# Twelve first tiles computed contraction-outermost beside the adaLN tiles

## The chip, the cores and the metric

One Trainium2 chip, all 8 cores. Every core runs the same program on its own copy of the inputs and keeps its own 32 tokens of the output. The metric is device time in microseconds (us) of the slowest core. The engines of a core are called PE (TensorE), ACT (ScalarE), DVE (VectorE), POOL (GpSimd) and SP (SyncE, whose queue issues the loads).

## The reference

Two blocks follow one another; the change touches the start of the first alone. In short:

```python
c_act = silu(c)
mod = c_act @ w_ada + b_ada                      # adaLN: 3 * 2048 numbers
shift, scale, gate = split(mod, 3)
h = rms_norm(x, norm1_w) * (1 + scale) + shift   # 256 tokens x 2048
proj = h @ w_in + b_in                           # q k v o z_a i f u b c z_b g_a g_b
h_b = b * causal_conv(c * u, conv_w)
y_b = (h_b * silu(z_b)) @ w_proj_b
```

All of it is in float32. The second block (HGRN2, a gated delta rule, PEER experts by top-k, final norm) is long, but the change leaves its work as it is.

## The kernel before

A weight matrix is cut into **tiles** of 128 output columns: 16 contraction chunks (k) of 128 x 128, 1 MB each, contiguous in memory with 8 KB for each partition. `TILES` lists all of them in the order in which PE takes them; `NO[tag, i]` is the place in it. SP loads tile n into one of five raw slots (`load`, L421 to 428) as soon as the tile that had the slot is done. For exactness on a fast path a float32 weight is cut in two: ACT rounds the tile to fp32r (`prepare`, L857, into one of three `w_hi` buffers) and DVE subtracts to get the rest (L1279, `w_lo`, written over the raw tile). The same is done with the activations (`h_hi`, `h_lo`). A "full" tile is then, for each k, three matmuls with the weights stationary and 256 tokens moving: hi*hi, hi*lo, lo*hi (L486 to L488), 48 in all, which add up in one of four PSUM banks.

The adaLN numbers have one row of activations, so there the weights move. A tile of kind "one" has two matmuls for each k, with the condition's two parts as the stationary operand and `w_hi` or `w_lo` moving (L492, L493, L495); a tile of kind "plain" moves the raw float32 weights past the unsplit condition (L483) and needs neither ACT nor DVE ahead of it. The result lies as a row; ACT copies it out (`take_rows`, L870), PE turns it into a column (`fold`, L522), and ACT adds the bias into `mod` (`take_folded`, L878). A third kind, "summed", is done on DVE.

The list begins with `FIRST_ADA`: 32 adaLN tiles, shift and scale in turn, "one" and "plain" in turn. Meanwhile x is loaded by ACT's queue (2 MB), squared on ACT (L961), reduced on DVE (L1338) and summed over partitions by one PE matmul (L559); the square root is at L964, its reciprocal and the product with x at L1341 and L1342. `h` is made in four quarters as the adaLN numbers come (`H_PARTS`; ACT L949 for `h_hi`, DVE L1311 and L1314 for `h_lo`). Only when all of it is there come the tiles u, c, b and zb for j = 0 to 15, each a full tile, with a summed adaLN tile (L529) after each of the first twelve j; after j = 0 stand the gate rows (48 small matmuls, L542 to L544). DVE mixes u and c by a convolution (L1371 to L1376) and forms the branch with b and zb (L1384, L1385, then the split L1288, L1289). After j = 1 DVE works out the gates of the first block (`first_gates`, L1353 to L1364).

The queues run in order: what stands behind a wait on ACT, DVE or SP waits too.

Of the kernel before, what the change touches and what calls it, by code (L numbers as in the profile page):

```python
# [26 lines left out]
P = 128  # L27
T = 256
# [34 lines left out]
FIRST_ADA = [i for k in range(KT) for i in (k, KT + k)]  # L63
# [3 lines left out]
def tile_list():  # L67
# [73 lines left out]
RAW, HI, BANKS = 5, 3, 4  # L141

# [41 lines left out]
def build(nc, a, out):  # L184
    ctx = ExitStack()
    with ctx:
# [36 lines left out]
        x_squares = cube(MG0, KT, T)  # L223
# [3 lines left out]
        wg = cube(MGHI, KT, 16)  # L227
        wg_hi, wg_lo = rounded_view("wg_hi", MGHI + 256, KT, 16), rounded_view("wg_lo", MGHI + 512, KT, 16)
        start_sum, start_rms = words(MGHI + 768, T), words(MGHI + 1024, T)
# [76 lines left out]
        def ew(n):  # L306
# [36 lines left out]
        cond_ready, par_in, cond_split, squares, summed, ss_ready, rms_ready = (  # L343
            sem("cond_ready"), sem("par_in"), sem("cond_split"), sem("squares"), sem("summed"), sem("ss_ready"), sem("rms_ready"))
# [12 lines left out]
        merge_done, x_back, wg2_in = sem("merge_done"), sem("x_back"), sem("wg2_in")  # L357
# [15 lines left out]
        v_turned, bv_ready, kk_ready, bc_ready, dex_ready, dex_done, dmask_done = (  # L373
            sem("v_turned"), sem("bv_ready"), sem("kk_ready"), sem("bc_ready"), sem("dex_ready"), sem("dex_done"),
# [7 lines left out]
        keys_in, final_in = sem("keys_in"), sem("final_in")  # L382
# [4 lines left out]
        keyscore, keyscore_copied, idx_ready, best_exp, slots_ready = (  # L387
            sem("keyscore"), sem("keyscore_copied"), sem("idx_ready"), sem("best_exp"), sem("slots_ready"))
# [7 lines left out]
        N_PARAMS = 5  # L396

# [21 lines left out]
        def _(sp):  # L419
# [9 lines left out]

            for n in range(NT):  # L430
                if n == NO["out", 3]:
# [3 lines left out]
                if n == NO["bk", 0]:  # L435

                    sp.wait_ge(merge_done, KT)
                    sp.dma_start(wg2, a["wg2"]).then_inc(wg2_in, 16)
# [8 lines left out]
            sp.dma_start(final_w, a["final_w"]).then_inc(final_in, 16)  # L447
# [6 lines left out]
        def _(pe):  # L454
# [1513 lines left out]
```

## Time and profile before

| what | us |
|---|---|
| runs shown: lowest, median, highest of 3 | 2124.47, 2286.91, 2292.72 |
| profiled execution: span of its slowest core | 2122.7 |
| its own time, by the run beside it in the times (2124.47) | 1.8 above the span |
| PE busy, DVE busy, ACT busy in the span | 1833.7, 1330.9, 915.1 |

The median of the three runs shown is 7.6% above the profiled execution, which goes with the lowest of them; its eight cores span 2111.8 to 2122.7, with mean granted clocks of 0.930 to 0.933. Times below are from the start of the span. Busy PE time counts pipelined matmuls by their whole duration; the spacing of their starts says what one costs.

### The profile page before, as it was taken

To read this page: it belongs to the slowest core of one execution; us is meant where nothing else is said; L and a number is where in the kernel's file an instruction comes from. 1 tells how busy PE (TensorE), PEld (TensorE's weight loads), DVE (VectorE), ACT (ScalarE), POOL (GpSimd) and SP (SyncE) were. 2 spreads that over 40 slices of the span, in tenths; PEclk is the share of its full clock that TensorE was granted. 3 is DMA by queue.
4 is the path that set the end of the run, shared out by engine and by line. 5 is a ranking of instruction groups with operands and counts; after the bars stand their busy time and mean duration, and the time that the engine had idled before them with its cause. 6 is when DMAs were issued, how large, how long until landed. Compare 5 with 4: busy or idle time off the path is not lost.

```text
span 2122.7 us, 35556 instructions; the slowest of 8 cores (2111.8 to 2122.7 us)
## 1 busy us (share of the span) xinstructions
PE 1833.7 (86%) x15804; PEld 1777.4 (84%) x15804; DVE 1330.9 (63%) x1339; ACT 915.1 (43%) x1085; POOL 124.7 (6%) x113
## 2 busy tenths in 40 slices
PE   6999999999999999999999999979999878883001
PEld 5789999999999999999999999968898878782000
DVE  3667878855444455555557675676566575846977
ACT  4543433444343455555544344545655573631000
POOL 3000000000000000000000000000000000014820
PEclk9999999999999999999999999999999988886555
DMA  9975666665555445445445666534444365788997
GB/s 307 309 240 188 225 233 221 217 214 182 179 180 184 172 161 168 168 159 168 170 159 191 209 218 235 183 120 132 131 157 158 120 217 181 255 294 295 340 337 250
DMA packets 60457, 436.64 MB, mean 206 GB/s; under 512 B 6896, under 2 KB 7536, under 8 KB 7664
## 3 DMA queue, kind: packets, MB, share of 16 engines
q1 hardware_dynamic: 50208, 364.53, 50.6%
q0 software_dynamic: 9216, 67.11, 9.3%
q10 hardware_dynamic: 880, 2.71, 0.4%
q8 instruction: 125, 2.05, 0.4%
q14 instruction: 28, 0.23, 0.0%
HBM read 434.07 MB, written 0.26 MB: 205 GB/s over the span
## 4 chain that ended last, share of the span: by engine, by line
PE 76%; DVE 8%; DMA 7%; ACT 4%; POOL 3%; issue 2%; SPq 0%; DVEq 0%; POOLq 0%; ACTq 0%
PE bank L486 20%; PE bank L488 20%; PE bank L487 20%; DMA arena<-in_peer_v,arena 5%; PE bank L483 3%; DVE w_lo L1279 3%; POOL arena L1901 2%; PE bank L493 2%; ACT w_hi L857 2%; PE bank L492 2%; DMA arena<-in_w_ada 1%; DMA arena<-in_w_in 1%; PE bank L745 1%; DMA arena<-in_w_query 1%; PE bank L522 1%
## 5 line engine op out<-in xcount | busy, mean ns | idle before, releaser
L1279 DVE TENSOR_TENSOR w_lo<-arena,w_hi 128x2048 fp32r<-128x2048 f32 x304 | 694.2, 2290 | 472.1 <-ACT w_hi L857 468.8
L486 PE MATMUL bank<-h_hi,w_hi 128*128 128x256 f32 x3008 | 865.8, 288 | 20.9 <-DVE w_lo L1279 10.2
L487 PE MATMUL bank<-h_lo,w_hi 128*128 128x256 f32 x3008 | 854.5, 284 | 0.0
L488 PE MATMUL bank<-h_hi,w_lo 128*128 128x256 f32 x3008 | 854.4, 284 | 0.0
L486 PEld LDWEIGHTS bank<-h_hi,w_hi 128*128 128x128 f32 x3008 | 580.7, 193 | 27.6 <-issue 17.8
L857 ACT ACTIVATE w_hi<-arena 128x2048 fp32r<-128x2048 f32 x304 | 579.5, 1906 | 31.5 <-DMA arena<-in_w_ada 18.8
L487 PEld LDWEIGHTS bank<-h_lo,w_hi 128*128 128x128 f32 x3008 | 580.9, 193 | 0.3
L488 PEld LDWEIGHTS bank<-h_hi,w_lo 128*128 128x128 f32 x3008 | 580.3, 193 | 0.0
L866 ACT ACTIVATE arena<-bank,par 128x256 f32<-128x256 f32 x144 | 68.5, 475 | 396.1 <-PE bank L488 395.8
L833 PE MATMUL bank<-arena,same_token 128*32 128x512 f32 x8 | 6.1, 927 | 174.7 <-DVE arena L1812 174.7
L833 PEld LDWEIGHTS bank<-arena,same_token 128*32 128x32 f32 x8 | 1.2, 157 | 179.2 <-issue 177.8
L486 PE MATMUL bank<-branch_hi,w_hi 128*128 128x256 f32 x512 | 144.9, 283 | 0.0
L487 PE MATMUL bank<-branch_lo,w_hi 128*128 128x256 f32 x512 | 144.9, 283 | 0.0
L488 PE MATMUL bank<-branch_hi,w_lo 128*128 128x256 f32 x512 | 144.9, 283 | 0.0
L493 PE MATMUL bank<-w_hi,own_parts 128*72 128x128 f32 (+1 forms) x832 | 122.2, 237 | 13.9 <-DVE own_parts L1289 7.9
L493 PEld LDWEIGHTS bank<-w_hi,own_parts 128*72 128x72 f32 (+1 forms) x832 | 112.1, 149 | 17.5 <-DVE own_parts L1289 8.8
L492 PE MATMUL bank<-w_lo,own_parts 128*36 128x128 f32 (+1 forms) x780 | 111.2, 234 | 0.0
L1875 POOL TENSOR_TENSOR arena<-arena,masks 128x256 f32<-128x256 f32 x16 | 11.6, 734 | 1685.2 <-ACT arena L1031 1062.1
L486 PEld LDWEIGHTS bank<-branch_hi,w_hi 128*128 128x128 f32 x512 | 98.3, 192 | 0.0
L487 PEld LDWEIGHTS bank<-branch_lo,w_hi 128*128 128x128 f32 x512 | 98.3, 192 | 0.0
L488 PEld LDWEIGHTS bank<-branch_hi,w_lo 128*128 128x128 f32 x512 | 98.3, 192 | 0.0
L492 PEld LDWEIGHTS bank<-w_lo,own_parts 128*36 128x36 f32 (+1 forms) x780 | 92.5, 119 | 0.2
(366 smaller groups left out, 2245.0 us busy)
## 6 DMA issues: line engine op xcount, KB each, us to landing
arena<-in_w_in SPq DMA_DIRECT2D x216, 1024.0 KB, 5.1
arena<-in_w_ada SPq DMA_DIRECT2D x48, 1024.0 KB, 8.1
arena<-in_w_out SPq DMA_DIRECT2D x32, 1024.0 KB, 6.3
arena<-in_w_pb SPq DMA_DIRECT2D x16, 1024.0 KB, 5.0
arena<-in_w_pa SPq DMA_DIRECT2D x16, 1024.0 KB, 5.9
arena<-in_w_query SPq DMA_DIRECT2D x16, 1024.0 KB, 16.4
arena<-in_x ACTq DMA_DIRECT2D x1, 2048.0 KB, 17.2
arena<-in_x SPq DMA_DIRECT2D x1, 2048.0 KB, 13.7
```

The lines of the kernel that those rows point to most:

```text
L483: ins = mm(bank[0:m, 0:P], operand[:, k, :], raw[s][:, k, :], start=first, stop=last)
L486: mm(bank[:, 0:T], wh, hi[:, k, :], start=first, stop=False)
L487: mm(bank[:, 0:T], wh, lo[:, k, :], start=False, stop=False)
L488: ins = mm(bank[:, 0:T], wl, hi[:, k, :], start=False, stop=last)
L492: mm(bank[0:m // 2, 0:P], operand[:, k, 0:m // 2], wl, start=False, stop=False)
L493: ins = mm(bank[0:m, 0:P], operand[:, k, :], wh, start=first, stop=last)
L522: ins = mm(bank[:, T:T + by.shape[1]], src[0:by.shape[0], 0:P], by, start=True, stop=True)
L745: ins = mm(banks[4][:, q * P:(q + 1) * P], dC[:, q, :], dD[:, q, :], start=True, stop=True)
L857: fn(w_hi[m % HI][:, :, :], raw[SLOT[m]], ACT.Copy).then_inc(rounded, 1)
L866: fn(dst, ended(tag, i)[:, 0:T], func, **kw).then_inc(tile_evac, 1)
L1279: v.tensor_tensor(w_lo[s][:, :, :], raw[s], w_hi[m % HI][:, :, :].bitcast(F32), ALU.subtract).then_inc(split, 1)
L1901: nc.gpsimd.indirect_dma_start(gathered[b], None, table, bass.IndirectOffsetOnAxis(ap=idx[:, i:i + 1], axis=0)).then_inc(g_landed[b], 16)
```

## The change

The first three j of u, b, c and zb, twelve tiles, leave the tile list. They are computed as a "wave": in round k, after the adaLN tiles of scale k and shift k (now in this order), the twelve tiles' matmuls of contraction chunk k - 1 are issued, 36 in a row, into the halves of six PSUM banks, where the sums stay through all 16 rounds. Their weights come in eight steps of two chunks, each by three loads of 512 KB, into two buffers; ACT rounds and DVE splits a step at once (128 x 3072).

All adaLN tiles are now of kind "one". They use the two remaining banks in turn. DVE adds the bias and forms the scale straight from the folded column in PSUM (`scale_and_shift`), so ACT's L878 goes. `h` is made chunk by chunk. The sum of squares is made by 16 float32 matmuls on PE, in place of DVE's reduction and one matmul. The twelve results are read from PSUM when the last round ends, and three mixes and branches follow on DVE. The list then goes on with j = 3; the gate rows follow that j, the gates of `first_gates` come after j = 4, and the twelve summed tiles follow j = 4 to 15. A few semaphores are merged, and later waits name the bank's own last user.

```diff
-FIRST_ADA = [i for k in range(KT) for i in (k, KT + k)]
+FIRST_ADA = [i for k in range(KT) for i in (KT + k, k)]
+WAVE = 3
+WAVE_TILES = 4 * WAVE
+WAVE_K = 2
+WAVE_STEPS = KT // WAVE_K
+WAVE_TAGS = ("u", "b", "c", "zb")
+WAVE_EVACS = [4 * j + t for j in range(WAVE) for t in range(3)] + [4 * j + 3 for j in range(WAVE)]
 IN2 = {"hq": 0, "hf": 8, "hi": 16, "hg": 24, "bq": 32, "bk": 36, "bv": 40, "bz": 48}
...
-    for n, i in enumerate(FIRST_ADA):
-        add("ada", i, "ada", i, "plain" if n % 2 else "one")
-    for j in range(KT):
+    for i in FIRST_ADA:
+        add("ada", i, "ada", i, "one")
+    for j in range(WAVE, KT):
         for tag in ("u", "c", "b", "zb"):
             add(tag, j, "in", IN1[tag] + j, "full")
-        if j < KT - LATE_ADA:
-            add("ada", 32 + j, "ada", 32 + j, "summed")
+        if j > WAVE:
+            add("ada", 28 + j, "ada", 28 + j, "summed")
...
+BANK = [6 + n % 2 if n < FIRST else (7, 6)[n - FIRST] if n < FIRST + 2 else n % BANKS for n in range(NT)]
+BANK_BEFORE = [max((m for m in range(FIRST, n) if BANK[m] == BANK[n]), default=None) for n in range(NT)]
...
+        wave_at = [(MG0, MG0 + WAVE_TILES * WAVE_K * P), (BLO, WK + 2816)]
+        wave_raw = [cube(at, WAVE_TILES, WAVE_K * P) for at, _ in wave_at]
+        wave_lo = [rounded_view(f"wave_lo{b}", at, WAVE_TILES, WAVE_K * P) for b, (at, _) in enumerate(wave_at)]
+        wave_hi = [rounded_view(f"wave_hi{b}", at, WAVE_TILES, WAVE_K * P) for b, (_, at) in enumerate(wave_at)]
+        wave_out = cube(MG0, WAVE_TILES, T)
         MG = cube(MG0, KT, T)
...
+            def load_wave(step):
+                if step >= 2:
+                    sp.wait_ge(wave_done, step - 1)
+                tiles = a["w_in"][IN1["u"]:IN1["ga"]].rearrange("(t j) p k c -> p t j k c", j=KT)
+                for j in range(WAVE):
+                    sp.dma_start(wave_raw[step % 2][:, 4 * j:4 * j + 4, :].rearrange("p t (k c) -> p t k c", c=P),
+                                 tiles[:, :, j, WAVE_K * step:WAVE_K * (step + 1), :]).then_inc(wave_landed[step % 2], 16)
             for n in range(NT):
+                if n < FIRST and n % 4 == 2:
+                    load_wave(n // 4)
                 if n == NO["out", 3]:
                     sp.wait_ge(tile_done, NO["ga", KT - 1] + 1)
...
-                if n >= BANKS:
-                    pe.wait_ge(tile_evac, n - BANKS + 1)
+                if 2 <= n < FIRST:
+                    pe.wait_ge(mod_ready, n // 2)
+                elif n >= FIRST:
+                    if BANK_BEFORE[n] is not None:
+                        evacuated(pe, BANK_BEFORE[n])
+                    elif BANK[n] < WAVE_TILES // 2:
+                        pe.wait_ge(wave_evac, 1 + max(WAVE_EVACS.index(2 * BANK[n] + m) for m in range(2)))
                 if PLAIN[n]:
                     pe.wait_ge(landed[SLOT[n]], 16 * (USE[n] + 1))
...
+            def wave(k):
+                step, at = divmod(k, WAVE_K)
+                cols = slice(at * P, (at + 1) * P)
+                pe.wait_ge(h_split, k + 1)
+                pe.wait_ge(wave_split, step + 1)
+                for w in range(WAVE_TILES):
+                    o = banks[w // 2][:, w % 2 * T:(w % 2 + 1) * T]
+                    wh, wl = wave_hi[step % 2][:, w, cols], wave_lo[step % 2][:, w, cols]
+                    mm(o, wh, h_hi[:, k, :], start=k == 0 and w % 2 == 0, stop=False, skip_group_check=True)
+                    mm(o, wh, h_lo[:, k, :], start=False, stop=False, skip_group_check=True)
+                    ins = mm(o, wl, h_hi[:, k, :], start=False, stop=k == KT - 1, skip_group_check=True)
+                    if k == KT - 1:
+                        ins.then_inc(wave_done, 1)
+                    if w == 3:
+                        fold()
+                if at == WAVE_K - 1 and k < KT - 1:
+                    ins.then_inc(wave_done, 1)
             pe.wait_ge(consts, 1)
             pe.wait_ge(cond_split, 1)
...
-                tile("ada", i, cact[:, :].unsqueeze(2) if PLAIN[NO["ada", i]] else cact_parts)
-                if t == 11:
...
+            for k in range(KT):
+                for i in (KT + k, k):
+                    tile("ada", i, cact_parts)
+                if k:
+                    wave(k - 1)
+                    continue
+                fold()
+                for q in range(4):
+                    pe.wait_ge(squares, q + 1)
+                    for n in range(4 * q, 4 * q + 4):
+                        ins = mm(banks[5][:, 0:T], ones[:, :], x_squares[:, n, :], start=n == 0, stop=n == KT - 1)
+                ins.then_inc(ss_ready, 1)
+            wave(KT - 1)
             h = (h_hi, h_lo)
...
-                    if j == 1 and tag == "u":
+                    tile(tag, j, h)
+                    if j == WAVE + 1 and tag == "u":
                         second_rows(1)
-                if j < KT - LATE_ADA:
-                    summed_tile(NO["ada", 32 + j])
...
+            def round_tile(n):
+                split_to[0] = n + 1
+                act.wait_ge(landed[SLOT[n]], 16 * (USE[n] + 1))
+                if n >= HI:
+                    act.wait_ge(tile_done, n - HI + 1)
+                fn(w_hi[n % HI][:, :, :], raw[SLOT[n]], ACT.Copy).then_inc(rounded, 1)
+            def round_wave(step):
+                act.wait_ge(wave_landed[step % 2], 16 * WAVE * (step // 2 + 1))
+                if step >= 2:
+                    act.wait_ge(wave_done, step - 1)
+                fn(wave_hi[step % 2][:, :, :], wave_raw[step % 2], ACT.Copy).then_inc(wave_rounded, 1)
+            def round_h(k):
+                act.wait_ge(mod_ready, k + 1)
+                act.wait_ge(xr_ready, k // 4 + 1)
+                fn(h_hi[:, k, :], x_first[:, k, :], ACT.Identity, bias=mod[:, k:k + 1],
+                   scale=w1s[:, k:k + 1]).then_inc(h_rounded, 1)
+            round_tile(0)
+            round_tile(1)
+            for k in range(KT):
+                for n in (2 * k, 2 * k + 1):
+                    take_rows("ada", FIRST_ADA[n], 2)
+                    if k and n % 2:
+                        round_h(k)
+                    if n + 2 < FIRST:
+                        round_tile(n + 2)
+                if k == 0:
+                    act.wait_ge(x_in, 16)
+                    for q in range(4):
+                        part = slice(4 * q, 4 * q + 4)
+                        fn(x_squares[:, part, :], x_first[:, part, :], ACT.Square).then_inc(squares, 1)
+                    round_wave(0)
+                    act.wait_ge(ss_ready, 1)
+                    fn(start_rms, banks[5][:, 0:T], ACT.Sqrt, bias=eps_col[:, :], scale=1.0 / D).then_inc(rms_ready, 1)
+                    round_h(0)
+                if k == 1:
                     link(fn(lbc[:, 0:2, :], cols("lb", 16).rearrange("p (l h) -> p l h", l=2), ACT.Exp))
                     act.wait_ge(params_in, 16 * N_PARAMS)
                     fn(wg_hi[:, :, :], wg, ACT.Copy).then_inc(wg_rounded, 1)
-                if 4 <= t < 8:
-                    act.wait_ge(x_in, 16)
-                    part = slice(4 * t - 16, 4 * t - 12)
-                    fn(x_squares[:, part, :], x_first[:, part, :], ACT.Square).then_inc(squares, 1)
-                if t == 12:
...
+            folds_to[0] = FIRST
+            prepare(FIRST)
+            for at, w in enumerate(WAVE_EVACS):
+                j, t = divmod(w, 4)
+                act.wait_ge(wave_done, WAVE_STEPS + (w | 1))
+                fn(wave_out[:, w, :], banks[w // 2][:, w % 2 * T:(w % 2 + 1) * T], ACT.Silu if t == 3 else ACT.Identity,
+                   bias=col(WAVE_TAGS[t], j)).then_inc(wave_evac, 1)
...
-            def scales(q):
+            v.tensor_scalar(scale_bias[:, :], cols("bada", 2 * KT)[:, KT:2 * KT], 1.0, None, ALU.add)
+            def split_tile(n):
+                split_to[0] = n + 1
+                dve.wait_ge(rounded, ROUND_NO[n] + 1)
+                v.tensor_tensor(w_lo[SLOT[n]][:, :, :], raw[SLOT[n]], w_hi[n % HI][:, :, :].bitcast(F32),
+                                ALU.subtract).then_inc(split, 1)
+            def split_wave(step):
+                dve.wait_ge(wave_rounded, step + 1)
+                b = step % 2
+                v.tensor_tensor(wave_lo[b][:, :, :], wave_raw[b], wave_hi[b][:, :, :].bitcast(F32),
+                                ALU.subtract).then_inc(wave_split, 1)
+            def scale_and_shift(k):
+                dve.wait_ge(folded, 2 * k + 2)
+                v.tensor_scalar(mod[:, k:k + 1], bank_of(2 * k + 1)[:, T:T + 1], col("bada", k), None, ALU.add)
+                v.tensor_scalar(w1s[:, k:k + 1], bank_of(2 * k)[:, T:T + 1], scale_bias[:, k:k + 1], col("norm1", k),
+                                ALU.add, ALU.mult).then_inc(mod_ready, 1)
+            def normalize(q):
                 part = slice(4 * q, 4 * q + 4)
-                taken("ada", KT + 4 * q + 3)
-                v.scalar_tensor_tensor(out=w1s[:, part], in0=mod[:, KT + 4 * q:KT + 4 * q + 4], scalar=1.0,
-                                       in1=cols("norm1", KT)[:, part], op0=ALU.add, op1=ALU.mult).then_inc(mod_ready, 1)
...
+            def split_h(k):
+                dve.wait_ge(mod_ready, k + 1)
+                dve.wait_ge(xr_ready, k // 4 + 1)
+                dve.wait_ge(h_rounded, k + 1)
+                link(v.tensor_scalar(x_first[:, k, :], x_first[:, k, :], w1s[:, k:k + 1], mod[:, k:k + 1],
+                                     ALU.mult, ALU.add))
+                v.tensor_tensor(h_lo[:, k, :], x_first[:, k, :], h_hi[:, k, :].bitcast(F32),
                                 ALU.subtract).then_inc(h_split, 1)
-            for t, i in enumerate(FIRST_ADA):
-                prepare(NO["ada", i])
-                if t + 1 in H_PARTS:
-                    scales(H_PARTS.index(t + 1))
-                if t - 2 in H_PARTS:
-                    rest_of_h(H_PARTS.index(t - 2))
-                if t == 3:
+            split_tile(0)
+            split_tile(1)
+            for k in range(KT):
+                if k < KT - 1:
+                    split_tile(2 * k + 2)
+                scale_and_shift(k)
+                if k == 0:
+                    dve.wait_ge(rms_ready, 1)
+                    link(v.reciprocal(start_rms, start_rms))
+                if k < 4:
+                    normalize(k)
+                if k < KT - 1:
+                    split_tile(2 * k + 3)
+                split_h(k)
+                if k == 2:
                     dve.wait_ge(par_in, 16)
                     dve.wait_ge(act_step, 1)
                     link(v.tensor_tensor(lbc[:, 2, :], lbc[:, 0, :], lbc[:, 1, :], ALU.add))
...
+                    split_wave(0)
+                elif k % 2 and k < KT - 1:
+                    split_wave((k + 1) // 2)
...
+            prepare(FIRST)
+            for j in range(WAVE):
+                dve.wait_ge(wave_evac, 3 * j + 3)
+                mix(j, wave_out[:, 4 * j, :], wave_out[:, 4 * j + 2, :])
+                dve.wait_ge(wave_evac, 3 * WAVE + j + 1)
+                gated_branch(j, wave_out[:, 4 * j + 1, :], wave_out[:, 4 * j + 3, :])
+                prepare(FIRST + 1 + j)
+            for j in range(WAVE, KT):
```

## Rows read from the trace of the kernel before

**Rows 1.** The page: the span and the cores.
```profile
span 2122.7 us, 35556 instructions; the slowest of 8 cores (2111.8 to 2122.7 us)
```

**Rows 2.** Busy time by stretch; columns: us, PE, PEld, DVE, ACT, POOL, clock, DMA.
```profile
62.00:67.00 5.00, 4.44 (x41) 4.09 (x42) 2.71 (x2) 1.51 (x4) 0.00 (x0) 0.66 0.73 272
100.00:110.00 10.00, 9.97 (x111) 8.10 (x110) 7.01 (x7) 3.48 (x10) 0.00 (x0) 1.00 0.99 323
198.00:204.00 6.00, 5.18 (x31) 5.21 (x32) 5.86 (x8) 0.47 (x1) 0.00 (x0) 0.72 0.44 146
```

**Rows 3.** PE in order of time, adaLN tiles; columns: start, length, what, idle before.
```profile
108.52 0.38 PE L522 MATMUL bank<-ones,rows 2*128 2x1 f32 x2
110.83 0.38 PE L522 MATMUL bank<-ones,rows 1*128 1x1 f32 x2
...
114.72 0.38 PE L522 MATMUL bank<-ones,rows 2*128 2x1 f32 x2
```

**Rows 4.** PE in order of time, the first j of u, c, b, zb.
```profile
155.07 0.28 PE L542 MATMUL bank<-h_hi,wg_hi 128*16 128x256 f32 x1
...
160.55 0.28 PE L486 MATMUL bank<-h_hi,w_hi 128*128 128x256 f32 x1
...
198.82 0.36 PE L486 MATMUL bank<-h_hi,w_hi 128*128 128x256 f32 x1 [2.99 <-DVE w_lo L1279]
...
212.25 0.28 PE L529 MATMUL bank<-ones,arena 128*128 128x1 f32 x2
...
235.51 0.28 PE L529 MATMUL bank<-ones,arena 128*128 128x1 f32 x2
```

**Rows 5.** Groups of instructions, first 125 us: busy, mean ns, idle before.
```profile
L1279 DVE TENSOR_TENSOR w_lo<-arena,w_hi 128x2048 fp32r<-128x2048 f32 x16 | 36.7, 2295 | 53.1 <-ACT w_hi L857 53.1
L857 ACT ACTIVATE w_hi<-arena 128x2048 fp32r<-128x2048 f32 x17 | 32.4, 1903 | 20.9 <-DMA arena<-in_w_ada 18.8 <-DMA arena<-in_w_in 2.1
...
L949 ACT ACTIVATE h_hi<-arena,mod,w1s 128x256 fp32r<-128x256 f32 x12 | 6.2, 587 | 0.0
...
L1342 DVE TENSOR_TENSOR arena<-arena 128x4096 f32<-128x4096 f32 x1 | 4.4, 4425 | 0.0
...
L961 ACT ACTIVATE arena<-arena 128x1024 f32<-128x1024 f32 x4 | 4.2, 1041 | 0.0
L1311 DVE TENSOR_SCALAR arena<-arena,w1s,mod 128x256 f32<-128x256 f32 x12 | 4.1, 408 | 0.0
...
L870 ACT ACTIVATE rows<-bank 2x128 f32<-2x128 f32 x15 | 3.8, 250 | 0.0
...
L1314 DVE TENSOR_TENSOR h_lo<-arena,h_hi 128x1024 fp32r<-128x1024 f32 x3 | 3.7, 1225 | 0.1
L1341 DVE RECIPROCAL arena<-arena 128x256 f32<-128x256 f32 x1 | 1.7, 1746 | 0.0
...
L1331 DVE TENSOR_TENSOR sel<-ones,ident 8x1024 f32<-8x1024 f32 x1 | 1.2, 1214 | 0.0
...
L964 ACT ACTIVATE arena<-bank,eps_col 128x256 f32<-128x256 f32 x1 | 0.5, 474 | 0.0
```

**Rows 6.** In order of time: start of the adaLN stage on PE and ACT; the sum's matmul.
```profile
18.66 0.60 PE L483 MATMUL bank<-arena,cact 128*1 128x128 f32 x4 [0.87 <-DMA arena<-in_w_ada]
...
22.05 1.91 ACT L857 ACTIVATE w_hi<-arena 128x2048 fp32r<-128x2048 f32 x1 [10.39 <-DMA arena<-in_w_ada]
...
60.27 0.70 PE L559 MATMUL bank<-arena,ones 128*128 128x256 f32 x2 [0.31 <-DVE arena L1338]
```

**Rows 7.** DMA, 20 to 30 us: packets; queue, packets, MB, share of 16 engines.
```profile
DMA packets 854, 3.35 MB, mean 335 GB/s; under 512 B 243, under 2 KB 474, under 8 KB 474
...
q10 hardware_dynamic: 424, 0.24, 10.5%
```

**Rows 8.** DMA, 100 to 125 us: packets.
```profile
DMA packets 1109, 8.07 MB, mean 323 GB/s; under 512 B 126, under 2 KB 126, under 8 KB 126
```

**Rows 9.** DVE in order of time, a step of the mix for j = 1.
```profile
174.78 1.00 DVE L1375 SCALAR_TENSOR_TENSOR arena<-arena,par 128x256 f32<-128x256 f32 x2
```

More of the change, by code:

```diff
@@ L342, in build @@
         act_step, dve_step, pool_step = sem("act_step"), sem("dve_step"), sem("pool_step")
-        cond_ready, par_in, cond_split, squares, summed, ss_ready, rms_ready = (
-            sem("cond_ready"), sem("par_in"), sem("cond_split"), sem("squares"), sem("summed"), sem("ss_ready"), sem("rms_ready"))
+        cond_ready, par_in, cond_split, squares, ss_ready, rms_ready = (
+            sem("cond_ready"), sem("par_in"), sem("cond_split"), sem("squares"), sem("ss_ready"), sem("rms_ready"))
+        wave_landed = [sem(f"wave{b}_landed") for b in range(2)]
+        wave_rounded, wave_split, wave_done, wave_evac = (
+            sem("wave_rounded"), sem("wave_split"), sem("wave_done"), sem("wave_evac"))
         xr_ready, mod_ready, h_rounded, h_split = sem("xr_ready"), sem("mod_ready"), sem("h_rounded"), sem("h_split")
@@ L553, in _ @@
             pe.wait_ge(consts, 1)
             pe.wait_ge(cond_split, 1)
-            for t, i in enumerate(FIRST_ADA):
-                tile("ada", i, cact[:, :].unsqueeze(2) if PLAIN[NO["ada", i]] else cact_parts)
-                if t == 11:
-                    pe.wait_ge(summed, 1)
-                    mm(banks[4][:, 0:T], ones[:, :], start_sum, start=True, stop=True).then_inc(ss_ready, 1)
-            fold()
+            for k in range(KT):
[10 more added lines that the diff above has]
+                ins.then_inc(ss_ready, 1)
@@ L563, in _ @@
+            wave(KT - 1)
             h = (h_hi, h_lo)
-            for j in range(KT):
+            for j in range(WAVE, KT):
                 for tag in ("u", "c", "b", "zb"):
-                    tile(tag, j, h, ahead=(h_split, 4) if j == 0 and tag == "u" else None)
-                    if j == 1 and tag == "u":
+                    tile(tag, j, h)
+                    if j == WAVE + 1 and tag == "u":
                         second_rows(1)
-                if j < KT - LATE_ADA:
-                    summed_tile(NO["ada", 32 + j])
-                if j == 0:
+                if j > WAVE:
+                    summed_tile(NO["ada", 28 + j])
+                if j == WAVE:
@@ L818, in _ @@
             key_scores(1)
[L820 removed]
+            evacuated(pe, NT - 1)
             pe.wait_ge(hn_four_ready, 1)
@@ L938, in _ @@
             fn(cact[:, :], cols("cond", KT), ACT.Silu).then_inc(cond_ready, 1)
-            def ada(i):
-                slot("ada", i)
-                take_rows("ada", i, 1 if PLAIN[NO["ada", i]] else 2)
-            def first_h(q):
-                act.wait_ge(mod_ready, q + 1)
-                act.wait_ge(xr_ready, 1)
-                for k in range(4 * q, 4 * q + 4):
-                    ins = fn(h_hi[:, k, :], x_first[:, k, :], ACT.Identity, bias=mod[:, k:k + 1], scale=w1s[:, k:k + 1])
-                ins.then_inc(h_rounded, 1)
@@ L972, in take_summed @@
                 fn(mod[:, i:i + 1], ended("ada", i)[:, 0:1], ACT.Identity, bias=col("bada", i)).then_inc(tile_evac, 1)
-            for j in range(KT):
+            for j in range(WAVE, KT):
                 for tag, dst, func in (("u", cu_, ACT.Identity), ("c", cc_, ACT.Identity), ("b", cb_, ACT.Identity),
@@ L1379, in _, with gated_branch @@
                 ins.then_inc(conv_mixed, 1)
+            def gated_branch(j, b, z):
+                dve.wait_ge(conv_mixed, j + 1)
+                link(v.tensor_tensor(cy, cy, b, ALU.mult))
+                link(v.tensor_tensor(cy, cy, z, ALU.mult))
+                keep_split(branch_hi[:, j, :], branch_lo[:, j, :], cy).then_inc(conv_done, 1)
+                dve.wait_ge(conv_done, j + 1)
+            prepare(FIRST)
[5 more added lines that the diff above has]
+                prepare(FIRST + 1 + j)
+            for j in range(WAVE, KT):
+                prepare(NO["u", j])
+                prepare(NO["c", j])
+                taken("c", j)
+                mix(j, cu_, cc_)
                 prepare(NO["b", j])
```

136 lines of the change are left out of this document (53 added, 83 removed).

## Prediction

> **What bounds the kernel now.** The profiled execution spans 2122.7 us [rows 1], and the lowest of the three runs shown, 2124.47, is its own time; the sum is made against that. The median shown, 2286.91, is 7.6% higher; no row explains it, and I forecast for executions like the profiled one.
>
> I read the busy time by stretch first. In the adaLN stage PE and the DMA engines are full together: from 100 to 110 us PE is busy 9.97 of 10 and the DMA share is 0.99, while DVE and ACT have time left [rows 2]. Then I read PE in order of time. A "one" tile with the fold beside it takes 2.31 (108.52 to 110.83), a "plain" one 3.89 (110.83 to 114.72) [rows 3]; a pair, 6.20. Four full tiles of one j take 23.26 (212.25 to 235.51), which is 0.121 for each of 192 matmuls [rows 4]. So the adaLN stage moves weights as fast as they can come, and the stage behind it is PE alone: 12 full tiles cost 70.
>
> The change reaches to the start of j = 3. That start stands at 212.25. In it are things that the change only moves behind j = 3: the gate rows, 5.48 (155.07 to 160.55), a PE wait of 2.99 for DVE, which is doing the first block's gates [rows 4], and the dip of the granted clock that follows it, 6 x 0.28 = 1.7 [rows 2]. What the new stage replaces is 212.25 - 5.48 - 2.99 - 1.7 = **202.1**. If the new stage ends later than 202.1, the kernel is slower by the difference.
>
> **The change part by part.**
>
> *PE, each round k.* Two "one" tiles with folds, 2 x 2.31 = 4.6, and 36 wave matmuls, 36 x 0.121 = 4.4: **9.0**. The 16 plain tiles become "one", which saves 16 x (3.89 - 2.31) = 25 of PE. That is the whole gain in sight, and PE must be the bound to get it.
>
> *DMA, each two rounds.* Four tiles, 4.19 MB at 323 GB/s [rows 8], 13.0, and a wave step of 1.57 MB in runs of 1 KB where the tiles have 8 KB. Nearest price: from 20 to 30 us the queue of the parameter loads moved 0.24 MB, nearly all 1 KB runs, in 10.5% of the 16 engines' time [rows 7], 0.24 MB in 1.05 us or 229 GB/s (with the tiny packets counted in). Bounds: 323 (no loss) and this 229. I take 229: 6.9, in sum 19.9, below the 21.2 found next, so hidden. What these rows don't have is the stride: each 1 KB is followed by 7 KB left out (a rival). SP waits for a wave buffer ahead of the next tile load; five slots hold more than two rounds, so this wait costs nothing.
>
> *ACT and DVE, each two rounds.* Every adaLN tile now needs ACT's 1.90 and DVE's 2.30 [rows 5]; a wave step is 1.5 times as wide, 2.86 and 3.44. ACT: 4 x 1.90 + 4 x 0.25 + 2 x 0.59 + 2.86 = 12.6. DVE: 4 x 2.30 + 3.44 + two h parts at 0.41 + 1.22/4 + hops, 1.7, and four tiny operations that read the fold from PSUM. These have no row: above nothing, below the 0.41 of a whole h chunk; I take 0.2 each, 0.8. In sum 15.1. Neither is full. But both work strictly in order, and that sets the pace. Let t be the moment when PE ends the second adaLN tile of a round whose step also has a wave piece:
> - t + 1.5: 12 wave matmuls are out, the fold (0.38) ends at t + 1.9; DVE's two operations, t + 2.3; ACT's h chunk 0.59, t + 2.9; only then, in ACT's queue, the second tile of the next round, t + 4.8; DVE splits it, t + 7.1; PE takes it with hops to **t + 9.5** (PE alone: 9.0).
> - Meanwhile ACT rounds the wave piece to t + 7.7. DVE does h_lo to t + 8.0, the wave piece to t + 11.4, then the split that stands ahead, t + 13.7, and only then the scale of the next round (its fold was there at t + 11.4): t + 14.1. h chunk t + 14.7, rounding t + 16.6, split t + 18.9, PE's tile ends at **t + 21.2**.
>
> So two rounds take 21.2, 10.6 each, against PE's 9.0 and DMA's 10.0. PE waits about 3.2 in every two rounds, on DVE's split.
>
> *The start.* The second tile lands at 18.66 as now [rows 6]; it must be rounded and split now, but that is off the path. The third landed 3.4 later (22.05); now a wave step lies ahead, 6.9, so it lands at 29.0 and the fourth at 32.3. ACT, in order, rounds the fourth (34.2), then squares x, 4 x 1.04, to 38.4. PE's sum of squares is 32 records; the two of the old sum took 0.70 [rows 6], so 11.2 (bounds: 7.8, twice a plain tile's 3.89 for its 32 records of half the columns, and 22.4, double the row), 35.3 to 46.5. Then root 0.47, reciprocal 1.75, a quarter of the product 1.1 [rows 5], and behind them in DVE's queue the fourth tile's split (52), h and the wave piece: the first wave starts at 56.5. In the kernel before this chain ran beside ten tiles; now it stands alone on PE's path.
> The next four rounds by the same steps: 9.7, then 13.4 (the once-only exponential and gate weights on ACT, the product), 11.6 and 11.8 (about 3 of once-only work on DVE, its longest 1.21 [rows 5]): 103.0. Ten rounds at 10.6: 209.0. The last two waves, 9.1: j = 3 starts at **218.1**.
>
> *Clock.* The early stage of before has a stretch of 62 to 67 us with a granted clock of 0.66: 5 x 0.34 = 1.7 [rows 2]. Taken: two such, 3.4 (bounds: none, and one a round, 27).
>
> *After the wave.* Twelve reads from PSUM on ACT, by the 0.47 of L964 5.6; three mixes and branches on DVE, ten operations of at most 0.5 [rows 9], 15 in all. PE has three split tiles ahead, 17.4, and the gate rows after j = 3; cover enough, so nothing. Without that cover up to 5. The summed tiles and the gates keep their cost and move.
>
> **Sum.** 218.1 + 3.4 - 202.1 = +19.4; 2124.5 + 19.4 = **2144**, 0.9% slower. Own range 2125 to 2165: the sum of squares -3 or +11, tiny operations, one or two us a round in the order of the queues.
>
> **Rivals.** About 2% (42 us) is what a measurement here can tell from no change.
>
> *A. The queues keep up and PE is the bound.* 14 rounds at 9.0 instead of the above: 56.5 + 126 + 9.1 = 191.6, -10.5: **2114**. For it: DVE is busy only 15.1 of 18, so small overlaps would do. Against: the chain above leaves PE waiting even if every hop is 0. Chance 0.20.
>
> *B. The strided 1 KB runs are slow, and DMA becomes the bound: slower.* It decides from the point where a wave step takes 11.7, 134 GB/s: then two rounds take 24.7 and, over 7.5 steps, the time passes 2% (2167). At 90 GB/s a step takes 17.5, two rounds 30.5, +70: **2214**. For it: the DMA engines were already full in this stage, and the tile loads queue behind the pieces. Against: 1 KB runs moved at 229 GB/s [rows 7]. Chance 0.15.
> The Trainium skill ("DMA: Bandwidth & Descriptors", "Latency and other measured facts") reports that copies whose rows lie at a large power-of-two pitch run slower, to less than half at the worst pitch. Here the pitch is 8 KB in a tile and 16 MB between tags; no row has such a load. By that rule the case would be B's.
>
> *C. The gaps keep dropping the clock.* PE now waits in nearly every round. If each brings a dip of 1.7, 16 of them add 27 to 218.1: 245.3 - 202.1 = +43, **2168**. For it: the stretch at 0.72 stands right behind a wait of 2.99 [rows 2, 4]. Against: PE stays busy 85% of a round. Chance 0.12.
> The Trainium skill ("TensorE: Matmul & The Clock Gate", "Why this matters for your kernels") advises against just this loop order: for few moving columns it would keep the contraction in one run, since waits between contraction steps make the clock swing. By that rule C is the result; the trace here shows one dip behind a wait of 2.99, and no row at all of a stage with a wait in every round.
>
> **How the numbers follow.** Main case 0.50, A 0.20, B 0.15, C 0.12, 0.03 for more than 42 faster: that needs j = 3 at about 160, and the loads alone (33.6 MB of adaLN tiles and 12.6 of pieces at 323 GB/s) take 143, x comes besides and two waves follow, so nearly nothing. Slower by over 2%: B 0.12, half of C, 0.02 of the main case: 0.20. Within: 0.77. Range 2100 to 2190: it takes in A, C and B's mild end and leaves out some 0.15.
>
> **What would show it.** Right: j = 3 starts near 220; PE's waits in the stage name DVE's split; the first wave matmul near 56; rounds alternate near 9.5 and 11.7; the DMA share falls below 0.95. A: rounds of 9.0 and PE full. B: ACT waits for the wave pieces' landing and the share stays near 1 at fewer GB/s. C: the granted clock below 0.9 over the stage. Wrong altogether: a shift behind j = 3 that equals none of this, such as a longer wait after j = 4.

## The result and the profile after

The changed kernel takes 1.0324 times as long as the kernel before (95% interval 1.0306 to 1.0343), some 69 us more; its profiled execution took 2188.61. All ratios here are of undisturbed executions of both kernels on the same chip; the medians of all runs (2196.02 and 2205.69) hold others too, and say nothing of the change.

The page of the changed kernel, span, engines and packets:

```profile
span 2186.9 us, 35695 instructions; the slowest of 8 cores (2160.8 to 2186.9 us)
PE 1833.8 (84%) x15834; PEld 1788.5 (82%) x15834; DVE 1366.3 (62%) x1394; ACT 938.1 (43%) x1065; POOL 123.4 (6%) x113
DMA packets 71401, 436.64 MB, mean 200 GB/s; under 512 B 7088, under 2 KB 20016, under 8 KB 20144
```

PE's busy time is what it was (1833.7 before); the span is longer by 64.2 (2186.9 - 2122.7). The spread of the cores, which was 11 us [rows 1], is 26.

The wave's first matmul of each tile (L605) and the first matmul of a full tile in the list (now L529), by line: count, durations, first and last start.

```profile
L605 PE MATMUL bank<-h_hi,wave_hi x192: 274/283/583, 69.9 to 271.0; 128*128 128x256 f32 x192
L529 PE MATMUL bank<-h_hi,w_hi x119: 278/283/384, 271.4 to 320.0; 128*128 128x256 f32 x119
```

So the first wave starts at 69.9 (56.5 was worked out) and j = 3 at 271.4 (218.1, or 221.5 with two clock dips). 271.4 - 202.1 = 69.3, where the whole span is 64.2 longer: the whole loss is in this stage.

Waits from 0 to 280 us: who waited for whom, us in total, times, longest. (ACT's L1013 rounds a tile, L1020 a wave piece, L1026 makes the h chunk, L939 copies the rows out of PSUM; DVE's L1401 splits a wave piece, L1408 forms the scale.)

```profile
...
PE bank L565 <- ACT rows L939: 51.9, 8, 19.0
ACT h_hi L1026 <- DVE w1s L1408: 49.1, 15, 3.9
ACT wave_hi L1020 <- DMA arena<-in_w_in: 42.0, 6, 9.3
DVE wave_lo L1401 <- ACT wave_hi L1020: 41.7, 7, 9.0
...
ACT w_hi L1013 <- DMA arena<-in_w_ada: 32.2, 4, 22.9
```

Read it from the end: ACT stands before loads, both of wave pieces and of adaLN tiles; the row copies (L939) stand behind them in ACT's queue; PE's fold (L565) waits for the copies. PE's longest waits name ACT, but ACT was waiting for DMA. The chain of waits says it directly, start and length (L455 issues the loads of tiles, L463 those of the wave):

```profile
14.79 4.90 SPq L455
19.74 27.85 DMA arena<-in_w_ada
47.61 1.91 ACT w_hi L1013
...
85.41 0.51 SPq L463
85.96 20.88 DMA arena<-in_w_in
...
118.50 0.51 SPq L463
119.06 16.67 DMA arena<-in_w_in
```

The last of the three loads of a wave step is there 20.9 after its issue; 6.9 was the price of the whole step in the sum. From 90 to 200 us, the tile loads and the wave loads with their median us to landing, then the least, median and most of the wave loads:

```profile
arena<-in_w_ada SPq DMA_DIRECT2D x16, 1024.0 KB, 18.1
arena<-in_w_in SPq DMA_DIRECT2D x9, 512.0 KB, 10.8
```
```profile
DMA to landing us min/median/max: 6.9/10.8/18.8
```

Yet the DMA engines are not full in this steady part (columns as in [rows 2]):

```profile
90.00:200.00 110.00, 77.75 (x775) 73.46 (x775) 57.89 (x59) 43.62 (x40) 0.00 (x0) 0.85 0.71 208
```

208 GB/s at a share of 0.71, where the kernel before had 323 at 0.99 [rows 2]. The wave's loads come slowly and hold back what is behind them in SP's queue, and between them DMA has gaps, since a wave buffer comes free late. SP's own waits in the first 270 us show that (L607 is the wave's last matmul):

```profile
SPq L463 <- PE bank L607: 83.2, 6, 18.0
```

A second loss comes with the late loads. Before 109.8 us PE waits 6.4 for the row copies, and from 106.2 to 116.5 the granted clock is 0.50, its lower level (1.2 GHz). The wave that everything waits for runs in it: on the chain a matmul takes 0.21, and 0.12 when the clock is back.

```profile
112.00 0.21 PE bank L605
...
116.75 0.12 PE bank L606
```
```profile
106.20:116.50 10.30, 6.67 (x29) 6.42 (x30) 5.88 (x4) 5.81 (x6) 0.00 (x0) 0.50 0.49 204
```

There are seven such stretches from 106 to 264 us, and PE is busy 31.8 us in them. So the clock costs at most half of that here, some 16 us (an estimate from these rows).

### The profile page after: what moved, and what is told of

The parts are those of the page before. It is cut to its first block, busy times and chain, and to the rows that moved or that the text cites. A ratio compares the mean times of both kernels' runs of the same rounds, so it can differ in the third digit from the quotient of the medians.

```text
span 2186.9 us, 35695 instructions; the slowest of 8 cores (2160.8 to 2186.9 us)
## 1 busy us (share of the span) xinstructions
PE 1833.8 (84%) x15834; PEld 1788.5 (82%) x15834; DVE 1366.3 (62%) x1394; ACT 938.1 (43%) x1065; POOL 123.4 (6%) x113
## 4 chain that ended last, share of the span: by engine, by line
PE 71%; DMA 11%; DVE 7%; ACT 4%; issue 3%; POOL 3%; SPq 1%; DVEq 0%; ACTq 0%; POOLq 0%
PE bank L529 19%; PE bank L530 19%; PE bank L531 19%; DMA arena<-in_w_in 5%; DMA arena<-in_peer_v,arena 4%; POOL arena L2028 2%; DVE w_lo L1371 2%; PE bank L536 1%; PE bank L526 1%; DMA arena<-in_w_ada 1%; ACT w_hi L926 1%; PE bank L535 1%; SPq L463 1%; PE bank L814 1%; PE bank L605 1%
## 5 line engine op out<-in xcount | busy, mean ns | idle before, releaser
L1371 DVE TENSOR_TENSOR w_lo<-arena,w_hi 128x2048 fp32r<-128x2048 f32 x276 | 629.8, 2290 | 393.2 <-ACT w_hi L926 391.7
L529 PE MATMUL bank<-h_hi,w_hi 128*128 128x256 f32 x2816 | 811.2, 288 | 18.3 <-DVE w_lo L1371 10.3
L530 PE MATMUL bank<-h_lo,w_hi 128*128 128x256 f32 x2816 | 800.5, 284 | 0.0
L531 PE MATMUL bank<-h_hi,w_lo 128*128 128x256 f32 x2816 | 800.4, 284 | 0.0
L529 PEld LDWEIGHTS bank<-h_hi,w_hi 128*128 128x128 f32 x2816 | 544.0, 193 | 24.8 <-issue 17.9
L530 PEld LDWEIGHTS bank<-h_lo,w_hi 128*128 128x128 f32 x2816 | 544.1, 193 | 0.3
L531 PEld LDWEIGHTS bank<-h_hi,w_lo 128*128 128x128 f32 x2816 | 543.9, 193 | 0.0
L926 ACT ACTIVATE w_hi<-arena 128x2048 fp32r<-128x2048 f32 x276 | 526.0, 1906 | 10.0 <-DMA arena<-in_w_in 3.3
L935 ACT ACTIVATE arena<-bank,par 128x256 f32<-128x256 f32 x132 | 62.8, 476 | 351.2 <-PE bank L531 351.0
L529 PE MATMUL bank<-branch_hi,w_hi 128*128 128x256 f32 x512 | 144.9, 283 | 0.0
L1394 DVE TENSOR_TENSOR w_lo<-arena,w_hi 128x2048 fp32r<-128x2048 f32 x32 | 73.3, 2290 | 64.9 <-ACT w_hi L1013 64.7
L536 PE MATMUL bank<-w_hi,cact_parts 128*2 128x128 f32 x512 | 70.9, 230 | 40.2 <-DVE w_lo L1394 39.9
L529 PEld LDWEIGHTS bank<-branch_hi,w_hi 128*128 128x128 f32 x512 | 98.3, 192 | 0.0
```

The costliest lines, as they stand in the source:

```text
L529: mm(bank[:, 0:T], wh, hi[:, k, :], start=first, stop=False)
L530: mm(bank[:, 0:T], wh, lo[:, k, :], start=False, stop=False)
L531: ins = mm(bank[:, 0:T], wl, hi[:, k, :], start=False, stop=last)
L536: ins = mm(bank[0:m, 0:P], operand[:, k, :], wh, start=first, stop=last)
L926: fn(w_hi[m % HI][:, :, :], raw[SLOT[m]], ACT.Copy).then_inc(rounded, 1)
L935: fn(dst, ended(tag, i)[:, 0:T], func, **kw).then_inc(tile_evac, 1)
```

## The experiments

**1. Contiguous pieces.** The twelve tiles' weights lie in memory as they are loaded.

```diff
-    sp.dma_start(wave_raw[...]..., tiles[:, :, j, WAVE_K * step:WAVE_K * (step + 1), :])
+    sp.dma_start(wave_raw[...], a["w_wave"][step, j])          # [partition, tag, 2 chunks], 4 KB a row
```

> The changed kernel, but the wave's weights lie in memory in the order in which they are loaded, so that a partition's row of one load is a single run of 4 KB where it was four runs of 1 KB at a pitch of 8 KB; nothing else differs. Theory R (the short strided runs are slow and hold up the queue of loads): the first wave moves from 70 us to under 60, rounds fall from about 13.4 to 10.6 to 12.2, j = 3 starts at 225 to 245 instead of 271, the time is 2143 to 2165. Theory Q (the in-order queues of ACT and DVE set the pace): under 10 us of change, 2180 to 2190. Theory C (granted clock dips behind each wait): like Q, unless the waits go.

Ratio 1.0066 (1.0037 to 1.0095): 0.7% slower than the kernel before in place of 3.2%. Lines, and 90 to 200 us:

```profile
L604 PE MATMUL bank<-h_hi,wave_hi x192: 303/305/582, 55.2 to 218.8; 128*128 128x256 f32 x192
L528 PE MATMUL bank<-h_hi,w_hi x240: 278/283/553, 219.2 to 319.7; 128*128 128x256 f32 x120
```
```profile
90.00:200.00 110.00, 104.89 (x1057) 100.29 (x1058) 75.47 (x67) 60.96 (x56) 0.00 (x0) 0.81 0.87 265
```

The first wave starts at 55.2 and j = 3 at 219.2. ACT's waits for wave pieces are gone, and the loads land sooner (90 to 200 us):

```profile
arena<-in_w_ada SPq DMA_DIRECT2D x18, 1024.0 KB, 12.6
```
```profile
DMA to landing us min/median/max: 4.6/7.4/8.5
```

Theory R holds for the start and the larger part; the rest of the loss is still there, and it lies where Q said. DVE and ACT of this version, in order of time (L1406 and L1407 read the fold, L1025 makes the h chunk, L1012 and L1393 round and split a tile, L1400 splits the wave piece):

```profile
93.83 0.27 DVE L1407 TENSOR_SCALAR w1s<-bank,arena,par 128x1 f32<-128x1 f32 x1
...
103.97 0.27 DVE L1407 TENSOR_SCALAR w1s<-bank,arena,par 128x1 f32<-128x1 f32 x1
104.28 0.60 ACT L1025 ACTIVATE h_hi<-arena,mod,w1s 128x256 fp32r<-128x256 f32 x1 [2.70 <-DVE w1s L1407]
104.78 1.90 ACT L1012 ACTIVATE w_hi<-arena 128x2048 fp32r<-128x2048 f32 x1
106.71 2.29 DVE L1393 TENSOR_TENSOR w_lo<-arena,w_hi 128x2048 fp32r<-128x2048 f32 x1 [2.47 <-ACT w_hi L1012]
...
109.71 3.35 DVE L1400 TENSOR_TENSOR wave_lo<-arena,wave_hi 128x3072 fp32r<-128x3072 f32 x1
112.98 2.28 DVE L1393 TENSOR_TENSOR w_lo<-arena,w_hi 128x2048 fp32r<-128x2048 f32 x1
115.18 0.21 DVE L1406 TENSOR_SCALAR mod<-bank,par 128x1 f32<-128x1 f32 x1
115.31 0.27 DVE L1407 TENSOR_SCALAR w1s<-bank,arena,par 128x1 f32<-128x1 f32 x1
```

From scale to scale 10.1 and 11.3: two rounds take 21.5, against 21.2 in the sum. ACT waits 2.70 for the scale, with a tile's rounding behind the h chunk; DVE does the wave piece and a split before it comes to the next scale.

This core, the slowest, and core 2 have a granted clock of 0.81 over the whole stretch. The other six have 0.97 to 0.99, so PE is busy for less of it; their j = 3 comes at 215.0 to 217.6, hardly sooner, since PE isn't what the rounds wait for. Core 4:

```profile
90.00:200.00 110.00, 97.93 (x1058) 92.87 (x1058) 74.49 (x67) 59.97 (x55) 0.00 (x0) 0.97 0.84 261
```

**2. Runs of 1 KB, dense.** The same copy, but each tag's 128 rows of 1 KB lie in one block.

```diff
+    sp.dma_start(wave_raw[...], a["w_wave"][step, j].rearrange("t p c -> p t c"))   # 1 KB runs at a pitch of 1 KB
```

> As the contiguous version, but in runs of 1 KB at a pitch of 1 KB (each 128 KB block is contiguous, a partition's row is still four runs). If the stride of 8 KB is what costs, it comes out like the contiguous version (within 5 us). If it is the number of runs (512 for each load instead of 128), it comes out like the changed kernel, 2185 to 2195. Theory Q: both like the changed kernel.

Ratio 1.0077 (1.0048 to 1.0106), j = 3 at 221.6 on the slowest core: like the contiguous version, whose interval overlaps. Short runs as such cost nothing that shows here.

**3. No loads after the second step.**

```diff
                 if step >= 2:                                   # load_wave
-                    sp.wait_ge(wave_done, step - 1)
+                    return
```

By further edits, not shown, ACT and DVE use what lies in the buffers.

> The changed kernel with the wave loads of steps 2 to 7 left out: ACT and DVE round and split what lies in the two buffers again, so the sums of the twelve tiles are of other weights. All work on PE, ACT and DVE stays. Theory R: the start stays as it is (first wave at 70), from the third step on rounds take 10.6 to 12, j = 3 starts near 240, time near 2160. Theory Q: rounds stay at 12.4 to 13.4 on average, time above 2175.

```profile
L529 PE MATMUL bank<-h_hi,w_hi x205: 278/283/553, 233.8 to 319.8; 128*128 128x256 f32 x103
```

The lower of its two times is 2165.07; the first wave starts at 71.6, and from there j = 3 comes after 162, where the sum had 161.6. So the start's loss stays with the first loads and the rounds' loss goes with the later ones.

**4. The shift tile plain again.**

```diff
-    for i in FIRST_ADA:
-        add("ada", i, "ada", i, "one")
+    for n, i in enumerate(FIRST_ADA):
+        add("ada", i, "ada", i, "plain" if n % 2 else "one")
```

By further edits, not shown, ACT and DVE pass over the plain tiles.

> The changed kernel with the second adaLN tile of each round of kind plain again (the shift tile needs neither rounding nor split; its matmuls are float32 as in the kernel before). PE has 1.6 us more in each round, ACT 1.9 and DVE 2.3 less, and the chain fold, scale, h, rounding, split, tile is gone. Theory Q: rounds drop towards PE's 10.6, j = 3 starts 20 to 30 earlier, 2160 to 2170. Theory R: the pieces still set the odd rounds, under 10 us of change, 2180 to 2190.

Ratio 1.0385 (1.034 to 1.043), j = 3 at 292.2. Neither theory said that it would gain nothing; it comes out slower still, at the edge of the changed kernel's interval. Its trace has ACT waiting 76.5 us for wave pieces where the changed kernel has 42.0, so freeing DVE gave nothing back while the loads were slow. Why they were slower than there is not settled.

**5. The exchange in ACT's queue**, on top of the contiguous version.

```diff
-    if k and n % 2:
-        round_h(k)
     if n + 2 < FIRST:
         round_tile(n + 2)
+    if k and n % 2:
+        round_h(k)
```

> The contiguous version with two neighbours exchanged in ACT's queue: in each round the rounding of the second adaLN tile of the next round stands ahead of the h chunk, no longer behind it. Theory Q' (with the stride gone, the chain fold, scale, h, rounding, split, tile sets the rounds at 9.7 and 11.3): rounds fall to PE's 9.0 to 9.3, j = 3 starts 15 to 19 earlier, at about 200, and the time is 2124 to 2130, no slower than the kernel before. Rival D (DMA: two rounds need 5.77 MB, 17.9 at 323 GB/s, and queues get in the way): rounds of 9.5 to 10.2, 5 to 12 earlier. Rival E (the second tile's rounding then waits for its landing and delays h): no change.

Ratio 0.9955 (0.9937 to 0.9972).

```profile
L528 PE MATMUL bank<-h_hi,w_hi x313: 278/283/415, 195.9 to 319.7; 128*128 128x256 f32 x157
```
```profile
90.00:200.00 110.00, 108.56 (x1198) 104.18 (x1196) 83.53 (x81) 72.04 (x72) 0.00 (x0) 1.00 0.92 294
```

Two neighbouring lines are worth 23 us on the slowest cores (219.2 to 195.9); 15 to 19 were expected. PE is now busy 108.6 of 110 at a granted clock of 1.00, its upper level (2.4 GHz), where it was busy 97.9 at 0.97 on core 4 of the contiguous version. Q' holds.

**6. Another start**, on top of that. The edit in short, not in the code's own lines:

```diff
 tile("ada", KT, cact_parts)
+for q in range(4): ...               # sum of squares on PE, between the first two adaLN tiles
 tile("ada", 0, cact_parts)
-if n < FIRST and n % 4 == 2: load_wave(n // 4)
+if n == 4 or 2 < n < FIRST and n % 4 == 2: load_wave(0 if n == 4 else n // 4)
-round_tile(2); round_tile(3); Square x 4; round_wave(0)          # ACT
+Square x 4; round_tile(2); round_tile(3); Sqrt; round_wave(0)
-scale_and_shift(0); reciprocal; normalize(0); split_tile(3)      # DVE
+split_tile(3); reciprocal; normalize(0); scale_and_shift(0)
```

> The version with the exchange, and the start in another order: x is squared and summed on PE between the first two adaLN tiles, before ACT waits for the third and fourth tile; the first wave's weights are loaded behind the fourth tile; root and product come ahead of the scale. By the steps of the sum: squares on PE from 21.8 to about 33, second tile to 36, first wave at 42 to 46 instead of 55, so 9 to 13 earlier than the version with the exchange, 2112 to 2120, 0.3 to 0.6% faster than the kernel before. Rival: the first wave still waits for its weights, landing at 30 to 35 and rounded and split behind four tiles: first wave at 50, 4 to 5 gained.

Ratio 0.9905 (0.9888 to 0.9923): a version that beats both kernels.

```profile
L604 PE MATMUL bank<-h_hi,wave_hi x192: 278/283/388, 42.2 to 182.1; 128*128 128x256 f32 x192
L528 PE MATMUL bank<-h_hi,w_hi x350: 278/283/415, 182.4 to 319.8; 128*128 128x256 f32 x175
```

First wave at 42.2, j = 3 at 182.4, 19.7 ahead of 202.1.

**7. Rows padded to 9 KB.**

```diff
+    shared["w_wave"] = np.concatenate([first, first[:, :, :, :2]], axis=3)    # 18 chunks a row, 16 used
```

> The changed kernel (runs of 1 KB, strided) with the twelve tiles' rows in memory padded from 8 KB to 9 KB (two chunks repeated at the end of a row, not loaded). If the pitch being a power of two is what makes the runs slow, it comes out like the dense version, 2143 to 2150. If it is the reading of 1 KB of every 8 or 9 KB as such, like the changed kernel, 2185 to 2195.

Ratio 1.0065 (1.0043 to 1.0086): like the contiguous version. But a copy of twelve tiles changes the distance between tags as well (to 3.4 MB), which I had not counted.

**8. The kernel before with all adaLN tiles of kind "one"**, no wave.

> The kernel before with all 32 early adaLN tiles of kind one (no wave): the other half of the change alone. PE has 25 us less in the stage. If the loads bind there (1 MB at 323 to 338 GB/s is 3.1 to 3.25 a tile, 6.2 to 6.5 a pair, and a pair takes 6.2 now), the stage's end moves by less than 5 us, 2120 to 2130. If the rounding and split of every tile in order binds (ACT 3.8, DVE 4.6 a pair), the same. Only if PE bound the stage by itself does it end up to 25 earlier, 2100.

2137.84 at best, beside 2129.44 for the kernel before on that chip: within 2%. Its first full tile starts at 142.4 where it was 129.0:

```profile
L486 PE MATMUL bank<-h_hi,w_hi x453: 278/283/415, 142.4 to 320.0; 128*128 128x256 f32 x151
```

The PE time that "one" tiles save is not only out of reach, the stage is 13 longer: PE waits 47.4 for DVE's splits in its first 145 us (19.2 in the first 130 before). In this order of the queues, rounding and splitting every tile just ahead of its use costs more than the plain tiles' matmuls.

**9. A copy with 8 KB rows**, tags 3 MB apart.

> The changed kernel with the twelve tiles' weights in a copy of their own in memory: runs of 1 KB at a pitch of 8 KB as in the changed kernel, but the tags lie 3 MB apart where they lay 16 MB apart. If the 8 KB from partition to partition is what makes the runs slow, it comes out like the changed kernel, 2185 to 2195. If the 16 MB between the tags is, like the padded version, 2143 to 2150.

Ratio 1.0088 (1.0068 to 1.0108): again close to it. The 8 KB from partition to partition is harmless to the time. It may not be free: from 90 to 200 us a wave load lands after 7.4 here and after 4.9 with the rows of 9 KB (medians). The distance between tags differs there too, so which of the two it is stays open.

**10. The queue order and start alone**, on the changed kernel's loads.

> The changed kernel with the exchange in ACT's queue and the other start, but with the strided weights as they were. If DMA sets the rounds there, the queue order gives only its part of the start: first wave near 50 to 60 instead of 70, rounds still 12 to 14 on the slowest core, 2165 to 2185. If the order of the queues were the larger cause, 2110 to 2140.

Ratio 1.0296 (1.0248 to 1.0344). The first wave starts at 54.6, but j = 3 at 276.8: the order gains nothing while the loads are slow. Its times, 2182.56 to 2196.41, lie at and above the end of what was expected.

**11 to 13. Tags 16 MB apart in a copy of their own; 17 MB apart; the matrix itself, one tag in a load.**

```diff
+    shared["w_wave"] = np.ascontiguousarray(first)                             # 11
+    shared["w_wave"] = np.concatenate([first, first[:, :1]], axis=1)           # 12
+    for t in range(4):                                                         # 13, from w_in
+        sp.dma_start(wave_raw[step % 2][:, t::4, :]..., tiles[:, t, 0:WAVE, WAVE_K * step:WAVE_K * (step + 1), :])
```

> The changed kernel with a copy of the matrix's u, b, c, zb part as the wave's source: the same strides (8 KB between partitions, 16 MB between tags), another place in memory. If the pitch of 16 MB is the cause, like the changed kernel, 2185 to 2195; if the place is, 2143 to 2150.

> The same copy with one tile repeated behind each tag, so that tags lie 17 MB apart. If a power of two between the tags is the cause, 2143 to 2150; if it is their distance (four far-apart places in one load), 2185 to 2195.

> The changed kernel with the wave's weights from the matrix itself, but four loads for each step, each of the three tiles of one tag, 1 MB apart, instead of three loads of the four tags, 16 MB apart. If far-apart tags within one load are the cause, 2143 to 2155. If any pitch of a power of two from 1 MB on is, 2175 to 2195. If the place of the matrix is, 2185 to 2195.

Ratios: 16 MB 1.0369 (1.0337 to 1.0401), 17 MB 1.0114 (1.0094 to 1.0135), by tag 1.0126 (1.0106 to 1.0145). Loads from 90 to 200 us, median us to landing, and the least, median and most of the wave loads, first of 16 MB, then of 17 MB:

```profile
DMA packets 7527, 21.59 MB, mean 196 GB/s; under 512 B 414, under 2 KB 5538, under 8 KB 5538
...
arena<-in_w_ada SPq DMA_DIRECT2D x14, 1024.0 KB, 20.2
arena<-in_w_wave SPq DMA_DIRECT2D x9, 512.0 KB, 10.6
```
```profile
DMA to landing us min/median/max: 6.7/10.6/23.2
```
```profile
DMA packets 10767, 28.71 MB, mean 261 GB/s; under 512 B 552, under 2 KB 8232, under 8 KB 8232
...
arena<-in_w_ada SPq DMA_DIRECT2D x18, 1024.0 KB, 13.4
arena<-in_w_wave SPq DMA_DIRECT2D x15, 512.0 KB, 7.3
```
```profile
DMA to landing us min/median/max: 5.6/7.3/10.4
```

Same runs, same partition pitch, same amount: one more megabyte between the tags takes a load from 10.6 to 7.3, the slowest from 23.2 to 10.4, and the stage's rate from 196 to 261 GB/s. It holds on every core: j = 3 starts at 241.5 to 284.0 with 16 MB and at 217.0 to 221.4 with 17. Place in memory is not it, distance is not it; four runs exactly 16 MB apart in one load are. By tag a rest stays: its interval lies above the contiguous version's, and j = 3 comes at 232.2 on the slowest core.

## Why the prediction was wrong

**The result lies on the side of rival B**, which had a chance of 0.15: slower by over 2%, with DMA at the end of what PE waits for. The range of 2100 to 2190 just misses it: 1.0324 times 2124.4 is 2193. Of B's signs ACT's wait for the pieces came; a share near 1 did not (0.71). What sets the pace is when the last load of a step lands, not the sum of the engines' work.

**The step that failed is the term of the wave loads.** I took 6.9 for a step of 1.57 MB, at 229 GB/s, from the parameter loads [rows 7], and called it a bound. Those are dense; a dense copy is no slower than they are (2), so the row was right and was not a row for this load. Reckoned in the same way, from MB and the engines' time in stretches where nearly only 1 KB runs move, the dense copy has 260 GB/s (1.74 MB in 67.0% of 10 us, 120 to 130); the changed kernel has 107 (86 to 94 us) and 196 (204.5 to 211).

```profile
q1 hardware_dynamic: 1592, 1.74, 67.0%
```
```profile
q1 hardware_dynamic: 687, 0.69, 80.7%
```
```profile
q1 hardware_dynamic: 820, 0.82, 64.5%
```

And what ACT waits for is the landing of a step's last load, up to 20.9 in the chain; the sum had no term for that. Its two ends: in the start 69.9 - 56.5 = 13.4, in the rounds (271.4 - 69.9) - (218.1 - 56.5) = 39.9, together 53.3 of the 69.3 (in the rounds with the clock's part, up to 16, where the sum took 3.4); the other 16.0 are what the sum gives without its clock term, 218.1 - 202.1. In the start it is seen on ACT: the third and fourth tile, 29.0 and 32.3 in the sum, are rounded at 45.2 and 47.6 in the changed kernel, at 28.8 and 32.4 in the contiguous version. I named the stride as unknown and left it out of the range's middle; with no row for it, the upper bound was open, and the range should have said so.

**The place in the stride was in part wrong too.** The sum suspected the 7 KB left out between runs; only rival B named the 16 MB between tags as well. The 7 KB cost no time (9); the 16 MB do (11 against 12).
The Trainium skill ("DMA: Bandwidth & Descriptors", "Latency and other measured facts") reports slow copies at large power-of-two pitches and full rate again with some padding, and infers that streams meet on the same memory channels. Experiments 11 and 12 agree with it (196 and 261 GB/s), for a pitch between runs of one partition, which it does not list; that channels are the mechanism no run here shows.

**"SP's wait for a wave buffer costs nothing" failed with it.** It held with quick loads: from 90 to 200 us of the contiguous version no engine's wait names a load. With slow ones a buffer is asked for late, and the adaLN tiles behind it land after 18.1 instead of 12.6 (medians from 90 to 200 us, changed kernel and contiguous version).

**The rest of the sum was right**, as the contiguous version shows term by term: first wave 56.5 worked out, 55.2 measured; two rounds 21.2 and 21.5; j = 3 at 218.1 and 219.2. In time, +19.4 was worked out; the versions with quick loads have 0.65 to 1.26% of 2124, which is 14 to 27. The chain through ACT's and DVE's queues was the reason, since taking one link out of it gave 23 us (5).

**Rival A** needed PE to be the bound. That came about only with the exchange (rounds of 9.1 to 10.3 instead of 10.1 and 11.3), not by small overlaps.

**Rival C** was not the cause, but its sign came and it is a part of the loss: over 90 to 200 us of the changed kernel the granted clock is 0.85, below the 0.9 that was named, and it costs up to 16 us (above). It follows the long waits for loads. Rounds with short waits don't bring it: six cores of the contiguous version have 0.97 to 0.99. The clock is 1.00 in the same loop order once PE is fed (5). Why two cores of the contiguous version stay at 0.81 no run here shows.
The Trainium skill ("TensorE: Matmul & The Clock Gate", "Why this matters for your kernels") advises against contraction in pieces with waits between; these stretches agree as to the waits (0.85 with long ones, 1.00 without), and the loop order without them costs no clock.

**What stays open:** why a step lands so late while the 16 engines are busy 0.71 of the time on average (the rows don't part the engines); why the cores differ so with the slow loads (j = 3 at 246.7 on core 1, 271.4 on core 2 of the changed kernel); how much of the rounds' 39.9 is the clock's; and the extra loss of experiment 4.

## What to carry to other kernels

A price from a dense load says nothing about a load that gathers several far-apart places; before a loop is turned inside out, look at the strides that its loads get. If one load gathers places that lie far apart at one round distance (16 MB here; 1 MB cost little), split the load by that index or pad. In an engine that works in order, put what is ready ahead of what waits for a long chain: two exchanged lines were worth 1.1%. And a saving on one engine (25 us of PE) is only had if the work that replaces it on the others is off the path: alone it made the stage longer.

## What was not expected of the hardware

Four runs of 1 KB exactly 16 MB apart in a load make it slow (the kernel's time 1.0324 and 1.0369), with runs 17, 3 and 1 MB apart (at 1 MB three runs to a load, else four) the kernel takes 1.0114, 1.0088 and 1.0126, where the contiguous version takes 1.0066. The DMA share did not show it: 0.71 at 208 GB/s, below the share of the contiguous version (0.87 at 265 GB/s), so a slow load can look like an idle one; the landing time is the row that shows it.
